# ScalarE issues the loads of the experts' down panels in the loop over the experts

**Trace summary.** One profiled execution on the slowest core, in us unless ns is written; L12 is line 12 of the kernel. 1 busy time (PEld: TensorE's weight loads), 2 busy tenths in 40 slices (PEclk: granted clock), 3 DMA queues, 4 the chain that ended last, 5 costly groups with the idle time before them and its releaser, 6 DMA issues.

```text
span 1737.1 us, 23105 instructions
## 1 busy us (share of the span) xinstructions
PE 1664.5 (96%) x8466; PEld 862.3 (50%) x8466; DVE 509.3 (29%) x1346; ACT 341.2 (20%) x688; POOL 143.4 (8%) x220
## 2 busy tenths in 40 slices
PE   7998899999999999999999998989999999999998
PEld 4784534444444444446665754454444444444443
DVE  2144712222222222261344334271222222222225
ACT  2101212121221211231222222021221212111122
POOL 0330100000000000000011011010000000000000
PEclk9969999999999999999999999999999999999999
DMA  9520689999999999654465575169999999999930
GB/s 312 210 79 25 241 346 420 420 420 421 420 420 421 419 419 417 230 186 182 148 240 195 181 277 194 49 265 418 420 420 421 421 420 420 421 420 419 417 137 28
DMA packets 118969, 535.85 MB, mean 308 GB/s; under 512 B 17736, under 2 KB 29080, under 8 KB 69119
## 3 DMA queue, kind: packets, MB, share of 16 engines
q1 hardware_dynamic: 95687, 470.30, 67.3%
q0 software_dynamic: 21360, 61.64, 9.8%
q10 hardware_dynamic: 1872, 3.22, 0.5%
HBM read 526.10 MB, written 23.87 MB: 317 GB/s over the span
## 4 chain that ended last, share of the span: by engine, by line
PE 75%; DMA 18%; DVE 3%; issue 1%; ACT 1%; SPq 1%; POOL 0%; ACTq 0%; DVEq 0%; POOLq 0%
PE ps L1179 21%; DMA weights<-in_w_exp_up 15%; PE ps L1056 12%; PE ps L1034 11%; PE ps L1193 9%; PE ps L1155 5%; PE ps L1172 3%; PE ps L1150 2%; PE ps L1141 2%; PE ps L1045 1%; DMA arena<-x_rows,arena 1%; PE ps L1186 1%; SPq L690 1%; PE ps L931 1%; PE ps L846 1%
## 5 line engine op out<-in xcount | busy, mean ns | idle before, releaser
L1179 PE MATMUL ps<-weights,x_feat 128*64 128x512 f32 x2016 | 454.3, 596 | 11.6 <-DMA weights<-in_w_exp_up 8.8
L1179 PEld LDWEIGHTS ps<-weights,x_feat 128*64 128x64 f32 x2016 | 148.2, 137 | 309.0 <-issue 268.1
L1193 PE MATMUL ps<-weights,arena 128*64 128x512 f32 x992 | 226.5, 598 | 1.0 <-ACT arena L1365 1.0
L1034 PE MATMUL ps<-x_feat,weights 128*128 128x288 f32 x832 | 213.0, 415 | 1.1 <-issue 1.1
L1034 PEld LDWEIGHTS ps<-x_feat,weights 128*128 128x128 f32 x832 | 161.5, 196 | 47.0 <-issue 5.2
L1987 DVE TENSOR_TENSOR y_low<-ps,split 128x512 fp32r<-128x512 f32 x128 | 88.5, 692 | 287.5 <-ACT split L1365 287.5
L1983 DVE SCALAR_TENSOR_TENSOR arena<-arena,ps 128x256 f32<-128x256 f32 x64 | 30.8, 482 | 423.0 <-ACT arena L1585 423.0
L2284 POOL DMA_INDIRECT arena<-x_rows,arena x64 | 64.4, 1006 | 925.2 <-DVE arena L1976 808.5
L1365 ACT ACTIVATE split<-ps 128x512 fp32r<-128x512 f32 x128 | 76.5, 597 | 287.8 <-PE ps L1193 287.8
L1193 PEld LDWEIGHTS ps<-weights,arena 128*64 128x64 f32 x992 | 65.7, 136 | 132.3 <-issue 130.9
L1056 PE MATMUL ps<-weights,x_feat 128*128 128x512 f32 x288 | 127.1, 596 | 3.1 <-ACT x_feat L1391 3.1
(11 more groups left out here) (271 smaller groups left out, 1337.4 us busy)
## 6 DMA issues: line engine op xcount, KB each, us to landing
weights<-in_w_exp_gate SPq DMA_DIRECT2D x126, 1024.0 KB
weights<-in_w_exp_up SPq DMA_DIRECT2D x126, 1024.0 KB
weights<-in_w_exp_down SPq DMA_DIRECT2D x124, 1024.0 KB
weights<-in_w_in_c SPq DMA_DIRECT2D x24, 1024.0 KB
arena<-in_state_ret POOLq DMA_DIRECT2D x20, 512.0 KB, 6.0
out_ret_sample<-arena POOLq DMA_DIRECT2D x20, 512.0 KB, 5.8
weights<-in_w_in_a SPq DMA_DIRECT2D x8, 1024.0 KB
weights<-in_w_ple_gate SPq DMA_DIRECT2D x8, 1024.0 KB
```

What stands on the lines that cost most here:

```text
L1034: last = pe.matmul(ps[:, 0:T], lhs(c), XT[:, c, :], start=(c == 0), stop=(c == n - 1))
L1179: last = pe.matmul(ps[64 * s:64 * s + 64, :], XGT[u][:, c, 64 * s:64 * s + 64], rhs, start=(c == 0), stop=(c == KC - 1))
L1193: last = pe.matmul(ps[64 * s:64 * s + 64, :], HT[u][:, c, 64 * s:64 * s + 64], wd[s][:, c, 512 * n:512 * n + 512], start=(c == 0), stop=(c ...
```

**Old kernel.**

| | us |
|---|---|
| median of 3 runs (1735.5 to 1743.94) | 1741.33 |
| the profiled execution | 1739.02 |
| its span, first to last instruction | 1737.1 |
| loop over the experts in layer 0, from the first gate_up | 224.4 to 725.1 |
| the same in layer 1 | 1179.4 to 1679.7 |
| TensorE busy | 1664.5 (96% of the span) |

**Computes.**

```
def moe(x, w_router, router_bias, w_eg, w_eu, w_ed, w_sg, w_su, w_sd):
    ...
    def expert_step(acc, ew):
        wg, wu, wd, gcol = ew
        h = jax.nn.silu(xt @ wg) * (xt @ wu)
        return acc + gcol[:, None] * (h @ wd).astype(F32), None

    acc, _ = lax.scan(expert_step, jnp.zeros((T, D), F32), (w_eg, w_eu, w_ed, gates.T))
    shared = ((jax.nn.silu(xt @ w_sg) * (xt @ w_su)) @ w_sd).astype(F32)
    return (acc + shared).astype(x.dtype).reshape(B, L, D)
```

**Change tried.** In the loop SyncE issues the gate panels alone. The down panel of pair p+2 is issued by ScalarE, as the last thing of its part of pair p, behind the copy of the second half of that pair's result, and without a wait of its own, since that copy has waited for the same down matmuls. The same loads go to the same slots and count the same semaphores. ScalarE's loop runs one turn less, and the turn before the last is written out behind it, since from pair 29 on there is no down panel left to issue. Panels loaded before the loop stay with SyncE.

```
                     for u in range(2):
                         for k in range(3):
-                            if isinstance(it, int) and u == 1 and k:
+                            if k == 2 or isinstance(it, int) and u == 1 and k:
                                 continue
-                            if k == 2:
-                                sp.wait_ge(bank_full[1], base[1] + 3 * u - 3 + 6 * it)
-                            else:
-                                sp.wait_ge(bank_full[0], base[0] + 2 * u - 3 + 4 * it)
+                            sp.wait_ge(bank_full[0], base[0] + 2 * u - 3 + 4 * it)
                             expert_panel(n0 + 3 * u + k, 4 * it + 2 * u, k)
...
+                n0 = NUM[(f"moe{l}",)]
...
-                        tail = isinstance(it, int) and it > 0
+                        tail = isinstance(it, int) and it == PAIRS // 2 - 1
...
                         act.wait_ge(bank_full[1], base[1] + uses(1, pr, 1 if last else 2 if tail else 3))
                         copy(YHI[:, 512:1024], PS[:, 1, :]).then_inc(sem("y_high", l), 1)
+                        if isinstance(it, int) and it and u or tail:
+                            continue
+                        num = n0 + 3 * u + 2
+                        for q in range(2):
+                            e = 4 * it + 2 * u + 4 + q
+                            src = A["w_exp_down"][l, e:e + 1] if isinstance(e, int) else A["w_exp_down"][l, bass.ds(e, 1)]
+                            act.dma_start(halves_of(wp(num))[q], src.rearrange("o (p c) n -> (o p) (c n)", c=2)
+                                          ).then_inc(slot_full[num % SLOTS], 16)
 
                 two_pairs(0)
-                with act.Fori(1, PAIRS // 2 - 1) as it:
+                with act.Fori(1, PAIRS // 2 - 2) as it:
                     two_pairs(it)
+                two_pairs(PAIRS // 2 - 2)
                 two_pairs(PAIRS // 2 - 1)
```

**Predicted.** TensorE was taken to bound each loop first, the DMA loads later. One down panel ahead of need, 5.2 us in each of two layers, other terms 0, gave +10.4 us: median 1751.7 us, range 1738 to 1758.

**Effect.** About level: a run takes 0.45% more time than it did.

| | before | changed |
|---|---|---|
| median of 8 runs, us | 1742.03 | 1750.12 |
| ratio, 95% interval | | 1.0045 [1.003, 1.0061] |
| profiled execution, us | 1739.02 | 1751.79 |
| first wait of gate_up for a load, layer 0 | pair 20 | pair 10 |
| pair 2 to pair 30, layer 0 / layer 1, us | 439.8 / 441.8 | 445.6 / 447.5 |

The change costs 8.1 us, 5.2 to 10.6 by the interval. The forecast was +10.4; it lies in both intervals.

A forecast was written before the change was run, and what follows sets the result against it.

The forecast's parts named there:

- TensorE sets the pace first, the loads later, and each loop ends on its loads: Expert loops before the change: 15.49 us a pair at first, 16.03 from pair 19; 6.1 and 8.1 us lost to loads.
- SyncE's and ScalarE's issues cost nothing: In the loop: SyncE drops two issues a pair, gain 0; ScalarE's two, 0.81 us, fit in 6.27 us idle.
- the idle time before the Silu was to shrink: Expected sign on ScalarE: its 6.27 us of idle time before the next pair's Silu shrinks but is not gone.
- The later issue costs nothing: Down panel issued 0.6 us later, behind a ScalarE copy, and needed only by the pair after next: cost 0.
- The two queues share the DMA engines in equal parts: Gate and down queues each get half while both have work; a down panel takes 10.5 us instead of 5.2.
- One down panel ahead of the need, once in each layer, 5.2 us: In each loop gate panels come behind one more down panel: 5.2 us once; first wait moves to about pair 10.
- The upper bound: Top of the summed cost over both layers: 2 x 5.4 + 1, given as +11.8 us.
- The engines stay full at 420 GB/s: In the loops the DMA engines' total rate stays at 420 GB/s with the added queue.
- Gathers and the end of the loop cost nothing: Gathers lose 2.5 us at worst of 3.1 free, cost 0; panels behind the loop cost 0, bound 1 us.
- no change: Rival: DMA engines serve the two queues so that gate panels are not held up; 1741.3 us, chance 0.20.
- faster: Rival: a single queue limits the loads to 401 GB/s and two queues fill gaps; 1727.0 us, chance 0.08.
- gathers late: Rival: three queues cost a gather 4 us where 3.1 are free; about 1780 us, chance 0.06.

The follow-up runs named there:

- sp_spread: Kernel before the change, with valid gather rows dealt out over the partitions; -12.8 us against the kernel before, ratio 0.9934.
- all_on_act: ScalarE issues every load of the loop, gate and down panels, in one queue; SyncE issues none there; +7.5 us against the kernel before, ratio 1.004.
- sp_behind_copy: Kernel before, SyncE still issuing everything, but the down panel only after ScalarE's last copy of the pair; +0.3 us against the kernel before, ratio 1.0003.
- half_on_act: Changed kernel, but SyncE issues the first of each down panel's two loads and ScalarE the second; +3.2 us against the kernel before, ratio 1.0019.
- the second trace: Trace of the changed kernel run again without edit beside the follow-up kernels; +11.4 us against the kernel before, ratio 1.0066.
- late_hidden: Changed kernel, but ScalarE issues the down panel of pair p+1 during pair p, behind the hidden-rows copy; +7.4 us against the kernel before, ratio 1.0042.
- late_split: Changed kernel, but ScalarE issues pair p+1's down panel behind its first copy of pair p's result; +15.2 us against the kernel before, ratio 1.0094.

**Where the prediction held and where it missed.**

*TensorE sets the pace first, the loads later, and each loop ends on its loads.* Borne out: sp_spread removes the second part alone, and the loss goes.

*SyncE's and ScalarE's issues cost nothing.* Borne out. The two issues take 0.85 us, of 6.5 us that are idle (0.81 and 6.27 were assumed). all_on_act issues six loads a pair from ScalarE and keeps the kernel before's pace up to pair 29. One sign was read wrong beforehand: the idle time before the Silu was to shrink, and the profile shows 6.49 us after 6.27, since it does not count an issue as busy time.

*The later issue costs nothing.* Borne out by sp_behind_copy. A detail was off: the issue doesn't wait for the copy in front of it. It begins at 493.56 while the copy runs to 494.00, 0.16 us after the copy began, not 0.60. So this moment of issue is 0.5 us earlier than in sp_behind_copy, where SyncE waits for the copy's end.

*The two queues share the DMA engines in equal parts.* 10.7 us from issue to landing, where 10.5 for the data were forecast at half share, and 50.8% against 49.8% of the engines' time while both have work. The Trainium skill's page "DMA: Bandwidth & Descriptors" has the rule in the section "Queues, rings and completion order": each DMA engine takes from its queues by turns. The trace agrees, with 261 packets of q10 to 242 of q1 in 9 us. Its rule that a second issuing engine saves issue time and nothing else (section "Issuing engines are not separate DMA queues") holds for the sum, 419 GB/s, and not for this kernel's time, which the order of landing changes.

*One down panel ahead of the need, once in each layer, 5.2 us.* Measured inside the loops: 5.8 and 5.7 in one trace, 4.6 and 4.5 in the other. The first wait moved by ten pairs in layer 0, as worked out from 5.2 / 0.54, and by nine in layer 1 (from pair 15 to 6), for which the prediction had no figure of its own. half_on_act gives 4.2 us in sum for half the bytes. The upper bound has a slip: a third of 16.03 is 5.3, not 5.4, which makes it +11.7 and not +11.8.

*The engines stay full at 420 GB/s.* This step missed. In 1430:1600, where both kernels wait for loads, the kernel before moves 420 GB/s and the changed one 412 (first and second line; the last two columns are the DMA share and GB/s); in 450:600 of layer 0 it is 420 and 411:

```profile
1430.00:1600.00 170.00, 167.14 (x948) 76.85 (x946) 36.85 (x119) 32.40 (x64) 11.27 (x11) 1.00 1.01 420
...
1430.00:1600.00 170.00, 166.06 (x942) 76.38 (x940) 38.16 (x121) 33.60 (x66) 11.30 (x11) 1.00 1.01 412
```

6.59 MB in 16.03 us are 411 GB/s, so the changed kernel moves just what its pairs need, and the kernel before still moves more than that, as work ahead. A reason that fits is that the slots come free at the pace of the slowest DMA engine, and that with the down panels already in, the others have less left to run ahead with. That is argued and not shown: the share stays at 1.01, so the profile shows no idle engine. I had the 16.03 in the sum, and the pace of the pairs did stay (16.11 us from pair 19 to 30 in layer 0, 16.04 in layer 1), so the rate that was taken wrong had no part in the time.

*Gathers and the end of the loop cost nothing.* Gathers: borne out, the down matmuls, turns and gathers show no new wait for a load. The end of the loop: the step from pair 29 to 30 is 17.12 us against 16.38 in layer 0, 0.7 us, inside the bound of 1; in layer 1, and in both layers of the second trace, it is no longer than before.

Of the rivals, "no change" falls by the two intervals, "faster" by the sum of 419 GB/s, and "gathers late" by the waits of the changed kernel. Late gathers do appear in late_hidden, where the issue is put beside them.

What stays open: the timed difference was 8.1 us in one comparison and 11.4 in another; the intervals overlap, and no run here separates the two. Single traces don't settle it either, as the parts outside the loops differ from one to the next: from pair 30 of layer 0 to pair 2 of layer 1 it is 512.8 us in the kernel before, 511.6 in sp_behind_copy and 517.2 in sp_spread. Why late_hidden costs 2.8 us more than its loops lose is open too.

**What to carry to other kernels.**

When the DMA engines are full, the order in which loads land is worth more than who issues them: loads of one stream that are needed in a known order belong in one queue, and a second queue should carry only what is as urgent as the first. In this kernel the price of a panel that goes ahead too early was its bytes, once a layer, and only where the lead was used up; one that came too late cost more (late_split). Look for the pair at which the first wait appears, since it tells the lead. And where loads set the pace at less than the mean rate of the traffic, look at how an irregular transfer is spread over the DMA engines: dealing out the gather's rows gave 12.8 us here, more than the change cost.

**What the runs showed of the hardware that I had not expected.**

How 0.30 MB of gathered rows are spread beside 6.29 MB of weights can matter in a stream that looks uniform: where loads set the pace, a pair of the changed kernel takes 16.04 to 16.11 us from pair 19 to 30, and about 15.75 with the rows dealt out, at the same bytes. A DMA issue on ScalarE does not wait for the copy in front of it: it starts 0.16 us after the start of a copy of 0.60 us here, and 0.01 us after it in all_on_act (at 680.89). And a gather of 0.30 MB goes from 8.4 to 10.8 us when the down loads are issued shortly before it, 2.4 us, close to the 2.5 us that eight packets waiting for one more packet each give as an estimate from the rates of the earlier trace rows.
